# Two-layer hybrid decoder on eight cores: layer begins and tail rearranged, HGRN2's masks ahead of the mix, a GLA projection block ahead of its products

### What is the reference?

```python
h = rmsnorm(x, norm_g)
p = einsum('btd,de->bte', h, w_in)
qa, fa, ia, za, qb, kb, vb, zb, rb, uc, zc = split(p)
log_f = logaddexp(log(lb), log1p(-lb) + log_sigmoid(fa))
o_a = recurrence(silu(qa), (1-lb)*sigmoid(-fa), ia, log_f)     # HGRN2, 6 heads, 64x64
log_g = log_sigmoid(rb @ gla_w2 + gla_b2) / 16
o_b = recurrence(qb/sqrt(32), kb, vb, log_g)                   # GLA, 6 heads, 32x64
o_a, o_b = head_rmsnorm(o)*silu(z)
y = gelu(s5(uc))                                               # 16 groups, 64 complex states
o_c = y*sigmoid(y @ w_glu + b_glu)*silu(zc)
out = x + concat(o_a, o_b, o_c) @ w_out
# recurrence: S_t = diag(a_t) S_(t-1) + k_t v_t^T ; o_t = S_t^T q_t
```

### What does the change do?

Both kernels execute the same operations; what changes is their order, and a few buffers and waits with it.

1. In every iteration with P0, mix(2Pm1+1) goes behind mask_H(2P0) on VectorE, and layer 1's final behind state_out(2P0). On TensorE block 0 of blocks_G(P1) goes ahead of att_G(2P0), block 1 stays.
2. In a layer's last iteration (i = 7, 16; "last") s5_scan goes ahead of the second state_out, and s5_out and gelu of the last quad follow in the same iteration; that gelu writes into E1 instead of oc. sample_gate, sample_norm and GpSimd's powers for them come earlier. hgp, glp and xfp, the stores of the last states, come an iteration later.
3. In the bubble, i = 8: the third chunk of w_in is loaded from the end of i = 7; ScalarE squares x (tiles 18, 19) behind the features instead of ahead; the GLU, transposes of x, scans, gates, the tables and scale_win(1,2) are in another order on all engines. tables_C of layer 1 moves to i = 9, two pieces at a time, and its temporaries into T4f; only ScalarE's move_mix(16) and tables_T wait for the last piece.
4. At the start, tables_G(0,0) moves from i = -1 to i = 0, behind state_out.
5. In the tail, residual rows of tiles 30 and 31 get buffers of their own (xin and hT[0]), loaded at i = 17 behind y_back; sample_out(1) goes ahead of the GLU; the final norm of tiles 26 and 27 moves to i = 17. The sample head's load goes ahead of y_back.

The core of the diff (TensorE, ScalarE, VectorE, GpSimd, SP in turn):

```diff
+        y4 = lambda Q: E1[:, 0:512].bitcast(BF16).rearrange("p (r k x) -> p r k x", r=4, k=2) if Q % 4 == 3 else y4_
...
+        XR = lambda T: (xin[:, :], hT[0][:, :, :].rearrange("p k t -> p (k t)").bitcast(F32))[T % 2] if T >= NTOT - 2 else xr[T % 2][:, :]
...
-            def blocks_G(P):
-                for n in range(2):
+            def blocks_G(P, part=(0, 1)):
+                for n in part:
                     feature(P, "G", n, list(zip(C_G, W_G))[2 * n:2 * n + 2], 8, "GLe")
...
+                if P1 is not None:
+                    blocks_G(P1, (0,))
+                if P0 is not None:
                     att_G(2 * P0)
                     state(2 * P0)
                 if Qi is not None:
                     s5_in(Qi, 1)
                 if P1 is not None:
-                    blocks_G(P1)
+                    blocks_G(P1, (1,))
                 if Pm1 is not None:
                     mix_transposes(2 * Pm1 + 1)
+                if G[1] == TAIL[1]:
+                    sample_out(1)
...
+                if i == NP:
+                    x_transposes(2 * P2)
+                    s5_glu(Qo, 0)
+                    s5_glu(Qo, 1)
...
+                if P0 is not None and P0 % NP == NP - 1:
+                    s5_out(P0 // 2, 0)
+                    s5_out(P0 // 2, 1)
...
+                if i == NP:
+                    x_transposes(2 * P2 + 1)
...
-                    elif G[l] == TAIL[l]:
-                        sample_out(l)
+                if G[0] == TAIL[0]:
+                    sample_out(0)
...
-                    a.wait_ge(*pool_p.at("Cm", T // NT))
+                    a.wait_ge(*pool_p.at("Cm5", T // NT))
...
+                    a.wait_ge(s["y4"], 1024 * (P // NP))
...
-                a.wait_ge(s["o1"], 4 * Q)
...
+                if Q % 4 < 3:
+                    a.wait_ge(s["o1"], 4 * Q)
+                else:
+                    a.wait_ge(s["Hq"], 2 * Q + 2)
...
+                if G[1] == TAIL[1]:
+                    sample_mT(1)
+                    square_y(2 * (Pm2 - 1), NTOT)
+                    square_y(2 * (Pm2 - 1) + 1, NTOT)
...
+                if i == NP:
+                    tables_sin(1)
+                    square_x(2 * P2)
+                if last:
+                    square_o(2 * P0 + 1)
+                    a.preload_act_table_set("gelu_apprx_tanh_and_others")
+                    gelu(P0 // 2, 0)
+                    gelu(P0 // 2, 1)
+                    move_mix(2 * P0)
+                else:
+                    lnexp_set()
...
+                if i == NP:
+                    move_hT(2 * P2)
+                    silu_set()
+                    tanh_glu(Qo, 0)
...
-                if T % NT == 0:
-                    v.wait_ge(*pool_p.at("Cm", T // NT))
...
                 if i == -1:
                     scale_win(0, 2)
-                    tables_G(0, 0)
+                if i == NP:
+                    tables_lb(1)
                 if Pm1 is not None and P0 is None:
                     mix(2 * Pm1 + 1)
                 if i == NP:
-                    tables_lb(1)
                     tables_EF(1)
+                    sample_mix(0)
+                    scans(P1)
+                    s5_gate(Qo, 0)
+                    s5_gate(Qo, 1)
+                    tables_bias(1)
+                    scale_win(1, 2)
+                if G[1] == TAIL[1]:
+                    sample_mix(1)
+                    sample_res(1)
+                    final(2 * (Pm2 - 1))
...
-                if Pm1 is not None and P0 is not None:
-                    mix(2 * Pm1 + 1)
                 Pm3 = pair_at(i - 3)
-                if Pm3 is not None and Pm3 >= NP:
+                if P0 is None and Pm3 is not None and Pm3 >= NP:
                     final(2 * Pm3 + 1)
...
                         sample_read(l, 11)
                 if P0 is not None:
                     mask_H(2 * P0)
+                if Pm1 is not None and P0 is not None:
+                    mix(2 * Pm1 + 1)
                 if Qi is not None:
                     s5_e(Qi, 0)
                 if P0 is not None:
                     mask_G(2 * P0)
                     state_out(2 * P0)
+                    if Pm3 is not None and Pm3 >= NP:
+                        final(2 * Pm3 + 1)
...
-                    if G[l] == 0 and l:
+                    if G[l] == 0:
                         tables_G(l, 0)
...
+                if last:
+                    s5_scan(Qi)
+                if P0 is not None:
                     state_out(2 * P0 + 1)
...
+                for l in range(NL):
+                    if G[l] == 7:
+                        sample_gate(l)
+                        for m in range(2):
+                            sample_norm(l, m)
...
-                if Qi is not None:
+                if Qi is not None and not last:
                     s5_scan(Qi)
+                if last:
+                    if P0 < NP:
+                        scale_win(1, 0)
+                    reduce_o(2 * P0 + 1)
...
+                    tables_F(1)
                     tables_B(1)
+                    sample_res(0)
...
+            def tables_C(l, k0, ri):
...
-                if i == NP:
-                    weights_in(1, 2)
-                if i == NP + 1:
+                if i == NP + 2:
                     weights_glu(1)
-                if i == NP + 2:
                     weights_out(1)
...
+                if i == NP + 1:
+                    tables_C(1, 0, 0)
+                    tables_C(1, 0, 1)
                 if P2 is not None:
                     scale_x(2 * P2)
...
+                if i == NP + 1:
+                    tables_C(1, 3, 0)
+                    tables_C(1, 3, 1)
                 if P0 is not None:
                     rstd_o(2 * P0)
...
+                if i == NP - 1:
+                    weights_in(1, 2)
...
+                if i == NP + 1:
+                    tables_C(1, 6, 0)
+                    tables_C(1, 6, 1)
...
+                if G[1] == TAIL[1]:
+                    rstd_y(2 * (Pm2 - 1))
+                    rstd_y(2 * (Pm2 - 1) + 1)
+                    p.wait_ge(s["ssq2"], 1)
+                    power(ssm[0:16, 2:3], ssm[0:16, 0:1], D).then_inc(s["rstd2"], 1)
...
-                sp.wait_ge(s["sty%d" % (T % 2)], 16 * (T // 2))
...
+                if T < NTOT - 2:
+                    sp.wait_ge(s["sty%d" % (T % 2)], 16 * (T // 2))
...
+                    sp.wait_ge(s["xs"], NTOT)
+                    sp.wait_ge(s["T2"], NTOT - 2)
+                sp.dma_start(out=XR(T), in_=(y0 if l else xp)[(T % NT) * 128:(T % NT + 1) * 128, :]).then_inc(s[LDR(T)[0]], 16)
 
...
-                if Pm1 is not None and Pm1 % 2:
-                    y_back(Pm1 // 2)
-                Pm3 = pair_at(i - 3)
-                if Pm3 is not None:
-                    y_store(2 * Pm3)
-                if Pm2 is not None:
-                    r_load(2 * Pm2)
...
+                if Pm1 is not None and Pm1 % 2:
+                    y_back(Pm1 // 2)
+                if Pm2 == NP * NL - 2:
+                    r_load(NTOT - 2)
+                    r_load(NTOT - 1)
+                Pm3 = pair_at(i - 3)
+                if Pm3 is not None:
+                    y_store(2 * Pm3)
+                if Pm2 is not None and Pm2 < NP * NL - 1:
+                    r_load(2 * Pm2)
...
                             sp.dma_start(out=ysm[:, :], in_=sx).then_inc(s["ss_y"], 16)
-                if P0 is not None and P0 % NP == NP - 1:
-                    l = P0 // NP
+                if Pm1 is not None and Pm1 % NP == NP - 1:
```

182 lines of the change are left out of this document (86 added, 96 removed).

### Where does the old version spend its time?

The page is one execution under the profiler, slowest core; times in us unless marked ns, Lnnn a source line. Parts: engine busy times, 40 slices in busy tenths (PEclk is TensorE's granted clock), DMA queues, the critical chain, the costliest instruction groups (busy, mean ns, idle before and its releaser), DMA issues.

```text
span 1085.6 us, 20693 instructions; the slowest of 8 cores (1073.4 to 1085.6 us)
## 1 busy us (share of the span) xinstructions
PE 750.7 (69%) x6513; PEld 483.4 (45%) x6566; DVE 707.8 (65%) x1198; ACT 522.2 (48%) x937; POOL 409.1 (38%) x378
## 2 busy tenths in 40 slices
PE   0546687988868887765345988798849687866152
PEld 0424465655554555434222646555527364634121
DVE  5587657563877686767386776756586859677433
ACT  2534656664736373533361565664554637362212
POOL 3284322211276227632065212321265724660200
PEclk9876879998989898977687979799988889897666
DMA  9960100204142303394702251201224311421023
GB/s 168 180 115 20 27 25 23 69 15 128 45 125 64 115 24 109 106 196 67 183 16 66 62 124 40 90 11 44 92 74 120 95 59 30 125 71 40 17 83 118
DMA packets 69801, 86.39 MB, mean 80 GB/s; under 512 B 44480, under 2 KB 49632, under 8 KB 69184
## 3 DMA queue, kind: packets, MB, share of 16 engines
q1 hardware_dynamic: 62288, 67.16, 20.9%
q0 software_dynamic: 7408, 17.90, 10.5%
HBM read 76.16 MB, written 22.57 MB: 91 GB/s over the span
## 4 chain that ended last, share of the span: by engine, by line
PE 43%; DVE 22%; issue 14%; DMA 9%; ACT 6%; SPq 3%; POOL 2%; DVEq 1%; ACTq 0%; POOLq 0%
PE pA L359 16%; PE pA L385 9%; PE pR L539 4%; DMA win<-w_in 3%; DMA xin<-y 2%; DMA xin<-xp 2%; DVE xr L1071 2%; PE pR L424 2%; DVE win L1077 1%; DVE m L1068 1%; DVE ob L1410 1%; DVE attH L1068 1%; PE pA L557 1%; PE pA L628 1%; DVE SGp L1068 1%
## 5 line engine op out<-in xcount | busy, mean ns | idle before, releaser
L359 PE MATMUL pA<-hT,win 128*128 128x256 bf16 (+2 forms) x1792 | 241.7, 300 | 23.2 <-ACT qs L718 11.1
L359 PEld LDWEIGHTS pA<-hT,win 128*128 128x128 bf16 (+2 forms) x1792 | 204.9, 119 | 51.6 <-issue 28.7
L385 PE MATMUL pA<-win,hT 128*128 128x512 bf16 x738 | 186.7, 409 | 26.5 <-DVE xr L1071 15.5
L385 PEld LDWEIGHTS pA<-win,hT 128*128 128x128 bf16 x768 | 76.5, 104 | 120.3 <-issue 50.1
L1619 POOL TENSOR_SCALAR rs_h<-rs_h 128x12 f32<-128x12 f32 x32 | 26.2, 819 | 235.9 <-DVE rs_h L1315 235.9
L1619 POOL TENSOR_SCALAR rs_x<-rs_x 128x1 f32<-128x1 f32 x32 | 9.5, 298 | 253.2 <-ACT xs L718 253.2
L1620 POOL TENSOR_TENSOR rs_h<-rs_h,mhalf 128x12 f32<-128x12 f32 x32 | 81.1, 2535 | 4.8
L718 ACT ACTIVATE vv<-pA 128x512 bf16<-128x512 f32 x64 | 30.5, 489 | 78.2 <-PE pA L385 78.1
L718 ACT ACTIVATE qk<-pA 96x512 f32<-96x512 f32 x32 | 18.4, 588 | 100.0 <-PE pA L359 100.0
L424 PE MATMUL pR<-Gq,Gk 32*128 32x128 bf16 x192 | 19.5, 236 | 64.7 <-DVE attH L1068 59.2
L347 PE MATMUL pA<-cb_sb,xs 128*128 128x128 bf16 x256 | 22.2, 237 | 53.8 <-POOL xs L1701 53.8
(11 more groups left out here) (279 smaller groups left out, 1855.3 us busy)
## 6 DMA issues: line engine op xcount, KB each, us to landing
xin<-xp SPq DMA_DIRECT2D x16, 512.0 KB, 4.8
xr<-xp SPq DMA_DIRECT2D x16, 512.0 KB, 3.9
y<-xr SPq DMA_DIRECT2D x16, 512.0 KB, 5.1
xin<-y SPq DMA_DIRECT2D x16, 512.0 KB, 4.5
xr<-y SPq DMA_DIRECT2D x16, 512.0 KB, 3.6
yp<-xr SPq DMA_DIRECT2D x16, 512.0 KB, 2.9
win<-w_in POOLq DMA_DIRECT2D x4, 1536.0 KB, 20.9
wout<-w_out POOLq DMA_DIRECT2D x4, 1024.0 KB, 13.7
```

The lines of the kernel that those rows point to most:

```text
L359: i = pe.matmul(A[a][0:w, b * 256:(b + 1) * 256], lhsT=win[:, k, c:c + w], rhs=hT[P % 2][:, k, :], start=(k == 0), stop=(k == 7))
L385: i = pe.matmul(A[a][:, :], lhsT=hT[P % 2][:, k, c * 128:(c + 1) * 128], rhs=win[:, k, C_IA + 512 * n:C_IA + 512 * n + 512], start=(k == 0 ...
```

### How fast was the old version?

| | us |
|---|---|
| median of 3 runs (lowest, highest) | 1087.11 (1086.75, 1087.85) |
| profiled execution, its own time | 1086.73 |
| its span (core 2, the slowest; all cores 1073.4 to 1085.6) | 1085.6 |
| PE / DVE / ACT / POOL busy | 750.7 / 707.8 / 522.2 / 409.1 |
| mean granted TensorE clock of core 2 (share of full speed) | 0.849 |
| first Hq of i = 0, 4, 7, 9, 13, 16 | 84.93, 294.37, 455.58, 587.02, 798.00, 969.14 |

### What happened to the run time?

New time over old: 0.9279, so faster.

The changed kernel takes 1009.36 us (median of 4 runs, 1008.16 to 1045.47), the one before, run beside it, 1087.48: a ratio of 0.9279 (95% interval 0.9252 to 0.9306), or 78 us less. Runs in which half the chip stood at a lower clock than the other half are left out of the ratio, the highest of each kernel, 1045 and 1130, among them. The forecast was 1017, from 998 to 1041.

The account below looks back on a forecast made before the run. No engine is full; TensorE and VectorE waiting for each other bound the kernel, besides waits at start, bubble and tail. 1086.73 - 20 - 8 - 12 - 30 = 1016.7, so 1017; own range 1005 to 1029, with rivals 998 to 1041.

Parts of the forecast that it names:

- Iterations (20 us): Iterations with a pair: attH and att_G come earlier, block 0 fills TensorE's wait; 20 us less, bounds 0 and 30.
- The start (8): Start: scans of pair 0 go some 10 us earlier without tables_G(0,0), part returned in i = 0; 8 us less, bounds 4 and 10.7.
- The turn (12, as 22.5 less 10): Turn of the layers: Hq of pair 8 22.5 us earlier, 10 given back in i = 9; 12 us less, bounds 2 and 20.
- the new lists with the old durations: Turn of the layers: reordered operations timed with durations from the kernel before put Hq of pair 8 at 564.5, 22.5 us earlier.
- a charge on i = 9: In i = 9: Cm's pieces delay GpSimd's queue, ScalarE's move_mix(16) and VectorE's products; 10 us more, bounds 3 and 20.
- The tail (30): Tail: earlier y_back and no wait ahead of residual(31) sum to 30.6; 30 us less taken, bounds 19 and 34.
- the 12 of the prediction: Tail: y_back starts near 1008 instead of 1020.11, 12 us earlier.
- its 18.6: Tail: between out_proj(28,29) and residual(31) only out_proj(30,31) remains, 9.6 of 28.2 us; 18.6 us less.
- 1: Iterations: VectorE's unchanged sum ahead of the second state_in decides, so 20 becomes 3; 1034 us, chance 0.22.
- 5: Iterations: att_G and the reading of pO set the chain of states, so 16 iterations lengthen by 4.8; 1114 us, chance 0.03.
- 2: In i = 9: GpSimd's chain behind the sample store takes the turn's gain, 12 becomes -6; 1035 us, chance 0.12.
- 3: Tail: y_back stays late behind the sample head's store and load, so the tail gives 19; 1028 us, chance 0.07.

Follow-up runs that it names:

- The run with 16 products: Changed kernel plus 16 extra 128x384 float products on GpSimd in i = 8, beside VectorE's tables_F and tables_B: 1011.25 us, ratio 0.9289.
- the runs with the halves: Kernel before with only VectorE's reorder (mix, final later): 1071.08 us; with only TensorE's (block 0 of G ahead of att_G): 1069.29 us; with both: 1064.46 us.
- three other variants: Changed kernel without layer 1's Cm: 1007.12 us; with residual rows of 30 and 31 in xr: 1017.71; with new bubble order and scale_x(20) ahead of Cm: 1009.06.
- the runs that were to decide it: Changed kernel, second chip: 16 GpSimd products plus 40 matmuls, 1013.28 us; GLU and gates earlier in bubble, 999.35; that order with 16 or 8 products, 1009.24, 1008.03.
- the fastest kernel: Changed kernel with a new order in the bubble alone (GLU ahead of x_transposes(18), its tanh ahead of tables_sin, gates ahead of scans): 999.35 us, ratio 0.9170.

### Why was the prediction right?

**Iterations (20 us).** 20.2 measured in i = 1 to 6 and 10 to 15, in the iterations named (4, 5, 6, 13, 14 and 15), nothing in 1 to 3 and 12. That the number fits so well is in part luck. i = 11 gains in the kernel with the reorder alone (i = 10 and 11 together 5.5 us less) and not in the changed one, where the clock takes it back. Alone the reorder is worth 23. That VectorE's sum ahead of the second state_in stays the same did not matter, as argued: VectorE was waiting there, and that wait went from 47.4 to 8.3 us. What was off: L430 still waits 33.3 us, not under 25.

**The start (8).** 5.8 in the changed kernel and 6.6 alone. The term is a little too high: i = 0 pays 4.8 to 5.3. The reason given for it was misread. Before, Cm's pieces did not hold up x tile 4: they ended by 92.23, and GpSimd then waited 4.29 us for ScalarE. In the changed kernel its xs comes right behind Cm, 9.6 us earlier (GpSimd, kernel before, core 2, then changed kernel, core 1):

```profile
96.52 0.22 POOL L1619 TENSOR_SCALAR rs_x<-rs_x 128x1 f32<-128x1 f32 x1 [4.29 <-ACT xs L718]
```

```profile
88.05 1.67 POOL L1759 TENSOR_SCALAR xs<-xin,rs_x 128x1024 bf16<-128x1024 f32 x1 [0.18 <-POOL rs_x L1683]
```

In neither kernel did TensorE wait for it. What i = 0 pays for is tables_G itself, 6.5 us there (88.13 to 94.64, changed kernel), part of it in a wait of 5.19 us for out_H that VectorE had at that place before.

**The turn (12, as 22.5 less 10).** 22.6 measured, as 31.9 less 9.3: the term that was mis-sized most, by 10 us and in the good direction. The step that failed is "the new lists with the old durations". In the old durations of scale_win(1,2) and tables_B lay what Cm on GpSimd beside them cost: 8.94 against 5.09 us for the first, 10.9 against 4.1 for the second. (tables_F, which ended before Cm began, took 3.7 us then and takes 3.7 now.) The prediction counted 17 us from the end of scale_win to the end of tables_B where residuals and tables now take 12.2 (520.75 to 532.98); with the 3.9 of scale_win that is 8.7 of the 9.4 us by which the turn beat 22.5. The run with 16 products put 2.0 and 6.4 us back into these operations and lost 5.2 in the turn. That price stood in the sum as a charge on i = 9, and not as a gain of the bubble that Cm leaves.

The charge on i = 9 was right in size (9.3 for 10) but for another reason. ScalarE's move_mix(16) did not wait for the sixth piece: Cm ended at 580.62 and move_mix began at 582.17, when pM was ready. By the runs, the reorder of the iterations makes i = 9 2.8 us longer (46.4 in the kernel with it alone, at a mean clock of 0.93 to 0.96 where it was 0.96 to 1.00). Without Cm the two cores at a mean clock of 0.93 take 47.1 and 47.3 us, the six at 0.79 to 0.80 49.6 to 49.8: some 2.5 us are the held clock's. With Cm the held cores take 54.2: 4.5 more. On a held core i = 9 is thus 10.6 us longer than before, as 2.8, 2.5, 4.5 and 0.8 that stays open; the median of 9.3 lies between these cores and the others (6.3 to 8.0 longer).

The Trainium skill's lock ("SBUF — State Buffer", section "SBUF: two separate sides") word for word would have cost i = 9 up to 28 us; Cm cost 3 to 4.5. The slowing of single products is there, as the rule has it (1.33 and 1.32 us for the first two of tables_G, 0.69 for a later one between two pieces of Cm): VectorE is busy 40.3 us in i = 9 with Cm and 33.7 without (core 1 of either). Part of these 6.6 us falls where VectorE would have waited.

**The tail (30).** 27.5. From Hq of i = 16 to y_back it takes 37.7 instead of 51.8 us, from there to the end 50.9 instead of 64.3 (medians of the cores): 14.1 for the 12 of the prediction, 13.4 for its 18.6. From the end of out_proj(29) to residual(31) it is 6.9 us now (992.23 to 999.12) instead of 28.2, as hoped; but from y_back's start to the end of the last gate it takes 23.7 us (959.64 to 983.35) against 19.4: the sample projection stands ahead of the GLU on TensorE until 974.95, 15.3 us after y_back's start where the GLU began 13.1 us after it before, and then sample_res and two finals stand ahead of the gates on VectorE until 978.64. The buffers for 30 and 31 are worth 8 us of it by the run without them.

**The rivals.** 1 and 5 are ruled out by the runs with the halves. 2 did not come: i = 9 is longer by 9.3, not by 15. 3 did not come: y_back starts right behind the head's load. The time lies below the forecast because of the turn, and would lie near 1000 but for the clock in i = 9 to 11, which no part of the sum had (the cores not held end at 991.5 to 998.6). Two errors, the price of Cm beside VectorE and the held clock, thus partly cancel.

What stays open is why four cores of the changed kernel, and all of some others, are held at 0.81 in these iterations. On the first chip 16 products in the bubble kept it away in all four executions, and three other variants had it in all of theirs, so there the kernel matters. Whether it is the rest ahead of i = 9 that matters is not shown, since the runs that were to decide it were taken on a chip where no kernel was held.

### What carries over to other kernels?

Durations read beside another engine's work carry that engine in them: when a block of GpSimd products moves away, the VectorE work that it leaves gets faster, and that gain has to be put beside the charge on the place where the block goes. A stall between two engines can be ended from either side, by bringing the awaited result forward or by filling the wait, and the two gains do not add up. When a gain at one place does not show at the end, compare the granted clock by stage and by core before looking for a new wait.

### What did the runs show of the hardware?

The granted clock of TensorE has a state that is neither of its two levels (0.5 and 1.0, 1.2 and 2.4 GHz): 0.81, to which the clock came back from every fall to 0.5 through some 160 us, on some cores of a chip and not on others that execute the same program in the same run. It cost the cores held 9 to 13 us in three iterations. It does not belong to particular cores: in another execution of the changed kernel (1008.16 us) the mean granted clock over the span is 0.866 to 0.873 on cores 2, 3, 6 and 7 and 0.894 to 0.899 on the rest, where the profiled one has 0.868 to 0.875 on 0, 1, 6 and 7. In both the cores held are whole pairs, 0 and 1, 2 and 3, or 6 and 7, and in the fastest kernel, on another chip, in its three executions of 998 to 1000 us, no core's mean is under 0.887.

The Trainium skill, "TensorE: Matmul & The Clock Gate", section "Seeing it yourself", tells of a limiter that sets the clock to 13/16, which is 0.8125, for a whole die. The value agrees. That a whole die is held, these traces do not show: cores 0 and 1 were held, 2 and 3 not, in one run, and the other way round in another.
